# Loading x already laid out as channels by tokens, instead of transposing it on TensorE

## The diff under test

The host also hands in `xT`, x as channels by tokens. SyncE loads it straight into `xT_all` in five column ranges (128, 128, 256, 256 and 264 tokens). ScalarE scales each range in place by g1. TensorE's transposes of x, their evictions and the waits that guarded their PSUM banks are gone. The plain tiles of x are still loaded, for the squares. The order of the first loads changes, a small exponential is put at ScalarE's start, and the second projection tile's first part no longer waits for transposes.

```diff
+XCUT = [0, P, 2 * P, 4 * P, 6 * P, TOKENS]
+XPART = [0, 1, 2, 2, 3, 3, 4, 4, 4]
...
+            def load_xT(c):
+                own = slice(XCUT[c], XCUT[c + 1])
+                sp.dma_start(xT_all[:, :, own], a["xT"][:, :, own]).then_inc(xT_in[c], 16)
+
+            def load_wqkv(i):
+                sp.dma_start(wqkv[:, 2 * i:2 * i + 2, :], a["wqkv"][:, 2 * i:2 * i + 2, :]).then_inc(wqkv_in[i], 16)
+
+            sp.dma_start(g1[:, :], a["g1"]).then_inc(g1_in, 16)
+            load_xT(0)
+            load_wqkv(0)
             load_x(0, 0, P, x_in)
+            for i in range(1, 4):
+                load_wqkv(i)
+            load_xT(1)
             sp.dma_start(cst[:, 0:K_MASK], a["cst"][:, 0:K_MASK]).then_inc(id_in, 16)
-            sp.dma_start(g1[:, :], a["g1"]).then_inc(g1_in, 16)
-            for i in range(4):
-                sp.dma_start(wqkv[:, 2 * i:2 * i + 2, :], a["wqkv"][:, 2 * i:2 * i + 2, :]).then_inc(wqkv_in[i], 16)
             load_x(1, 1, P, x_in)
             sp.dma_start(cst[:, K_MASK:], a["cst"][:, K_MASK:]).then_inc(cst_in, 16)
+            for c in range(2, 5):
+                load_xT(c)
             sp.dma_start(sinkb[:, :], a["sinks"].partition_broadcast(P)).then_inc(sinks_in, 16)
...
             for t in range(2, NT):
-                sp.wait_ge(xT_ps, 2 * t - 2)
                 sp.wait_ge(x_sq, t - 1)
                 load_x(t, t % 2, P if t < NPT else NDEC, x_in)
...
-            def evict_x(t, half):
-                act.wait_ge(xT_ps, 2 * t + 1 + half)
-                for k in range(4 * half, 4 * half + 4):
-                    o = A(xT_all[:, k, t * P:(t + 1) * P], PS[:, 6 if half else 7, (k % 4) * P:(k % 4 + 1) * P], ACT.Copy,
-                          scale=g1[:, k:k + 1])
-                o.then_inc(xs_ok, 1)
+            def scale_x(c):
+                act.wait_ge(xT_in[c], 16)
+                for k in range(KD):
+                    xk = xT_all[:, k, XCUT[c]:XCUT[c + 1]]
+                    o = A(xk, xk, ACT.Copy, scale=g1[:, k:k + 1])
+                    if k % 4 == 3:
+                        o.then_inc(xs_ok, 1)
...
-            evict_x(0, 0)
-            evict_x(0, 1)
+            scale_x(0)
             square_x(0)
+            scale_x(1)
             evict_qkv(0)
-            evict_x(1, 0)
-            evict_x(1, 1)
             square_x(1)
             evict_q(0)
             for t in range(1, NT):
                 b = t - 1
                 if t + 1 < NT:
                     square_x(t + 1)
-                    evict_x(t + 1, 0)
-                    evict_x(t + 1, 1)
+                    if XPART[t + 1] > XPART[t]:
+                        scale_x(XPART[t + 1])
                 softmax(b)
                 evict_qkv(t)
...
+            pe.wait_ge(mem0, 7)
+            qkv(0, range(KD))
+            qkv(1, range(FIRST))
             pe.wait_ge(id_in, 16)
-            pe.wait_ge(mem0, 7)
-            pe.wait_ge(x_in[0], 16)
-            turn_x(0, 0)
-            turn_x(0, 1)
-            qkv(0, range(KD))
-            turn_x(1, 0)
-            turn_x(1, 1)
-            qkv(1, range(FIRST))
             turn_qk(0)
             for t in range(1, NT):
                 scores(t - 1)
-                if t + 1 < NT:
-                    turn_x(t + 1, 0)
-                    turn_x(t + 1, 1)
                 qkv(t, range(FIRST, KD))
```

More of the change, by code:

```diff
@@ L308, in build @@
         x_rstd = sem("x_rstd")
-        xT_ps = sem("xT_ps")
+        xT_in4 = sem("xT_in4")
         xs_ok = sem("xs_ok")
@@ L437, in build @@
         yp_in = [sem("yp_in%d" % i) for i in range(4)] + wxy_in + x_in2
-        YP_IN = [0, 0, 0, 0, 64, 64, 48, 48, 64]
+        YP_IN = [16, 16, 16, 16, 64, 64, 48, 48, 64]
+        xT_in = yp_in[0:4] + [xT_in4]
         o_out = [sem("o_out0"), sem("o_out1"), id_in]
@@ L860, in evict_qkv @@
                 A(v_all[0:NDEC, t + 1, :], PS[96:96 + NDEC, 4, ATTN + KV - 3 * DQ:DQ], ACT.Copy, scale=r8).then_inc(v_ok, 1)
+            act.wait_ge(mem0, 7)
+            A(warm[:, :], mhalf[:, :], ACT.Exp)
             act.wait_ge(g1_in, 16)
-            act.wait_ge(mem0, 7)
             def square_x(t):
@@ L1589, in _ @@
             MM, TR = nc.tensor.matmul, nc.tensor.transpose
[L1591 to L1601, removed]
             def scores(b):
@@ L1618, in qkv @@
                     if k % 4 == 0:
-                        pe.wait_ge(xs_ok, 2 * t + 1 + k // 4)
+                        pe.wait_ge(xs_ok, 2 * XPART[t] + 1 + k // 4)
                     if t == 0 and k % 2 == 0:
@@ L1645, in values @@
                 pe.wait_ge(ptd_ok, b + 1)
-                pe.wait_ge(xs_ok, 2 * min(b + 2, NT - 1) + 2)
                 if b >= 1:
@@ L1658, in turn_qk @@
                 pe.wait_ge(rot_ok, t + 1)
-                pe.wait_ge(xs_ok, 2 * min(t + 1, NT - 1) + 1)
                 if t >= 1:
@@ L2057, in layout @@
     ck, cv = n["cache_k_win"][0], n["cache_v_win"][0]
+    x = np.concatenate([n["x_prompt"][0], n["x_sample"][:, 0]], 0)
     out = {
-        "x": np.concatenate([n["x_prompt"][0], n["x_sample"][:, 0]], 0),
+        "x": x, "xT": tiles(x.T),
         "cst": cst, "payload": pay, "g1": n["ln1_g"][0].reshape(KD, P).T, "g2c": n["ln2_g"][0].reshape(KD, P).T, "gna": gna,
```

## The computation

```python
def rmsnorm(x, g):
    xf = x.astype(jnp.float32)
    y = xf * lax.rsqrt(jnp.mean(xf * xf, axis=-1, keepdims=True) + EPS)
    return (y * g.astype(jnp.float32)).astype(x.dtype)

def in_proj(x, ln_g, w_in):
    B, T, _ = x.shape
    u = rmsnorm(x, ln_g) @ w_in
    q, k, v, xl, yg = jnp.split(u, SPLITS, axis=-1)
    return (q.reshape(B, T, N_HEADS, HEAD_DIM), k.reshape(B, T, N_KV_HEADS, HEAD_DIM),
            v.reshape(B, T, N_KV_HEADS, HEAD_DIM), xl, yg)
...
def merge_and_ffn(x, attn, lru_h, yg, gn_attn, gn_lru, w_out, ln2_g, w_rg, b_rg, w_re, b_re, wg, wu, wd):
    lru_out = jax.nn.gelu(yg) * lru_h
    m = jnp.concatenate([rmsnorm(attn, gn_attn), rmsnorm(lru_out, gn_lru)], axis=-1)
    x = x + m @ w_out
    B, T, D = x.shape
    f = hier_moe(rmsnorm(x, ln2_g).reshape(B * T, D), w_rg, b_rg, w_re, b_re, wg, wu, wd)
    return x + f.reshape(B, T, D)
```

## Baseline

| | before |
|---|---|
| median of 3 runs | 826.24 us (826.08 to 828.62) |
| time of the profiled execution | 825.75 us |
| its span | 822.9 us |
| mean granted TensorE clock | 0.947 of full |
| TensorE matmul busy | 747.6 us (91%) |
| VectorE / ScalarE / GpSimd busy | 396.3 / 226.1 / 219.2 us |
| moved by DMA | 172.78 MB, mean 210 GB/s |

### Its profile

The page is one execution under the profiler, slowest core; times in us unless marked ns, Lnnn a source line. Parts: engine busy times, 40 slices in busy tenths (PEclk is TensorE's granted clock), DMA queues, the critical chain, the costliest instruction groups (busy, mean ns, idle before and its releaser), DMA issues.

```text
span 822.9 us, 11675 instructions
## 1 busy us (share of the span) xinstructions
PE 747.6 (91%) x4323; PEld 365.6 (44%) x4323; DVE 396.3 (48%) x1079; ACT 226.1 (27%) x549; POOL 219.2 (27%) x258
## 2 busy tenths in 40 slices
PE   6899999679999998999999915999999999999866
PEld 3666666436666664555555511323223232233322
DVE  0555655646284674567665563233333333222258
ACT  2756676511415235312111200111111111111123
POOL 1001100010111211122332257455544454431111
PEclk9999999778999998999999956999999999999978
DMA  9300120040101001577321766899999999999387
GB/s 326 142 27 26 41 103 1 5 157 1 40 18 58 0 1 51 211 268 298 127 78 52 272 256 200 334 409 421 410 416 412 417 414 415 417 414 406 139 335 283
DMA packets 32168, 172.78 MB, mean 210 GB/s; under 512 B 8915, under 2 KB 10123, under 8 KB 21850
## 3 DMA queue, kind: packets, MB, share of 16 engines
q1 hardware_dynamic: 21954, 153.30, 46.9%
q0 software_dynamic: 9632, 17.39, 5.8%
q10 hardware_dynamic: 528, 1.36, 0.5%
HBM read 154.90 MB, written 27.50 MB: 222 GB/s over the span
## 4 chain that ended last, share of the span: by engine, by line
PE 79%; DVE 8%; issue 5%; DMA 3%; ACT 3%; POOL 0%; DVEq 0%; SPq 0%; ACTq 0%; POOLq 0%
PE PS L1910 21%; PE PS L1926 10%; PE PS L1624 7%; PE PS L1761 6%; PE PS L1769 6%; PE PS L1745 4%; PE PS L1736 4%; PE PS L1625 3%; PE PS L1653 2%; PE PS L1725 2%; PE PS L1609 2%; DMA BIG<-ypair 2%; PE PS L1809 1%; PE PS L1640 1%; PE PS L1947 1%
## 5 line engine op out<-in xcount | busy, mean ns | idle before, releaser
L1910 PE MATMUL PS<-BIG,RD 128*32 128x512 f32 x1536 | 172.6, 602 | 22.5 <-DVE RD L1522 21.0
L1910 PEld LDWEIGHTS PS<-BIG,RD 128*32 128x32 f32 x1536 | 48.6, 111 | 128.9 <-issue 128.9
L759 POOL DMA_INDIRECT RD<-xtab,rot x96 | 96.8, 1008 | 30.3 <-issue 29.4
L1926 PE MATMUL PS<-BIG,RD 128*32 128x512 f32 x672 | 86.8, 592 | 0.0
L1500 DVE SCALAR_TENSOR_TENSOR RD<-RD,PS 128x256 f32<-128x256 f32 x25 | 10.5, 421 | 129.4 <-ACT RD L1001 129.4
L1624 PE MATMUL PS<-BIG 128*128 128x512 f32 x128 | 66.8, 604 | 3.8 <-DMA BIG<-in_wqkv 2.2
L1001 ACT ACTIVATE RD<-PS 128x256 f32<-128x256 f32 x25 | 9.6, 385 | 194.5 <-PE PS L1910 188.0
L783 POOL DMA_INDIRECT ypair<-RD,pids x25 | 25.9, 1034 | 131.1 <-DVE RD L1516 116.5
L1745 PE MATMUL PS<-BIG 128*128 128x344 f32 x192 | 58.8, 468 | 0.0
L1761 PE MATMUL PS<-BIG 128*128 128x512 f32 x128 | 58.2, 598 | 0.0
L1769 PE MATMUL PS<-BIG 128*128 128x512 f32 x128 | 57.7, 595 | 0.0
(11 more groups left out here) (293 smaller groups left out, 1051.8 us busy)
## 6 DMA issues: line engine op xcount, KB each, us to landing
BIG<-in_wexp SPq DMA_DIRECT2D x33, 2048.0 KB, 19.7
BIG<-in_wexp SPq DMA_DIRECT2D x29, 1024.0 KB, 23.6
BIG<-ypair SPq DMA_DIRECT2D x8, 1024.0 KB, 8.9
xin<-in_x SPq DMA_DIRECT2D x13, 512.0 KB, 4.0
BIG<-in_wxy SPq DMA_DIRECT2D x4, 1024.0 KB, 4.7
xin<-in_wexp SPq DMA_DIRECT2D x4, 1024.0 KB
BIG<-x2d SPq DMA_DIRECT2D x1, 4096.0 KB
out_y<-RD SPq DMA_DIRECT2D x8, 512.0 KB, 3.7
```

The source lines that it names most:

```text
L759: pool.indirect_dma_start(xg[:, p3, j * CHUNK_D:(j + 1) * CHUNK_D], None, xtab.rearrange("t (q e) -> (t q) e", q=NQ), bass.IndirectOffsetO ...
L1910: o = MM(PS[own, 2 + p2, :], xgT[:, p2, at:at + STRIP], wgu[expert(n, j) % NG][:, k * 512:(k + 1) * 512], start=(k == 0), stop=(k == KD - 1))
L1926: o = MM(PS[own, 5 + half, :], hT[:, p2, k, own], wdn[expert(n, j) % ND][:, at:at + 512], start=(k == 0), stop=(k == KF - 1))
```

## A guess before measuring

The prediction took TensorE as the limit, without idle time from about 30 to 143 us. A start later by 9.5 us less 6.1 us of transposes gave about +3.5 us: 829.8 us, range 824.5 to 835.0.

## Measured

Run time went up by 0.67%.

The changed kernel takes 832.09 us (median of 10 runs, 827.22 to 837.15) against 827.01 us (median of 10, 823.06 to 829.25): ratio 1.0067, 95% interval 1.0039 to 1.0095. It is slower by 5.1 us. The profiled execution took 831.49 us, its span is 829.3 us.

The account below looks back on a forecast made before the run.

Parts of the forecast that it names:

- The delay of the loads: Second copy of x, 4.2 MB queued ahead of the sinks and tile 2 of x at 403 GB/s: 10.5 us more.
- The strongest case against the forecast: Tile 2's landing at 28.34 us was a tail of few engines; added bytes delay it only 4 us, time about 823 us.
- The cost of the start: Late loads hold back tile 0's softmax; second scores start near 54.5 us instead of 45.01 us, +9.5 us, TensorE idling meanwhile.
- the 2 us of slack that it gave the transposes of E: Transposes of E, begun at 38.26 us before the change, had 2 us of slack; they would end some 9 us later.
- The saving of the transposes: Seven groups of x transposes leave the loop, six in periods that TensorE fills: 6 x 1.02 = 6.1 us off the path.
- ScalarE's scaling in place: Scaling moves into ScalarE's wait for the maxima; 256-column passes take about 3 us every second tile, which just fits.
- The sum: Start cost less transposes saved: +9.5 - 6.1 = about +3.5 us, later stages shifting with it.

## Afterwards

### Why the prediction was right, and which terms were off

**The main cause.** The kernel became slower by 5.1 us (832.09 against 827.01 us, ratio 1.0067, interval 1.0039 to 1.0095) because x is read a second time, and two small loads on which the first attention tile waits, the sinks and tile 2 of x, were queued behind those 4.2 MB. With only the order of the queue changed, so that both stand ahead of the last three ranges of the copy, the same kernel took 817.45 us, 14.6 us less, and was faster than the kernel before (ratio 0.9904, interval 0.9875 to 0.9934). With either of the two moved alone it took 832.87 and 833.67 us, no gain. Of the 14.6 us, 11.7 us are there when the last attention scores start (144.71 against 156.39 us). The two gates cover each other: in the changed kernel the softmax of tile 0 is free to start, by both, within 0.2 us, at 45.02 us.

**The delay of the loads.** The forecast was 4.2 MB at 403 GB/s, 10.5 us, hence the sinks at 29.5 us and tile 2 of x at 39 us. They landed at 31.02 and by 40.48 us, 11.84 and 12.1 us later than before. This step held; its size was 1.3 us too small for the sinks. Most of that is the cutting: the last three ranges come in pieces of 1024 bytes, and the queue then moved 351 GB/s (22 to 29 us). With these ranges in one load, in pieces of 3 KB, it moved 396 GB/s and the sinks landed at 29.90 us, 1.1 us earlier. The strongest case against the forecast, that the old landing of tile 2 at 28.34 us was only a tail into which the bytes would fit, did not hold: it moved by more than the bytes' time. The Trainium skill, page "DMA: Bandwidth & Descriptors", section "Queues, rings and completion order", says that descriptors are consumed in ring order on each engine; the trace agrees, a load of 4 KB landing 11.84 us later behind 4.2 MB.

**The cost of the start.** The second scores were forecast at 54.5 us, 9.5 us late, and came at 56.88 us, 11.87 us late. This is the term that was mis-sized, by 2.4 us. The forecast followed the load of tile 2 alone from its landing to the softmax and put that at 43 us. Less the 2 us of slack that it gave the transposes of E, this makes about 9 us by its own steps, where it wrote 9.5. The softmax came at 45.02 us: 1.5 us of the difference from the load's landing, 0.3 us from the scaling of 256 columns (3.28 us against "about 3") and 0.2 us from a wait for the maxima.

The chain that ended last does not run through that load but through the sinks and through a fall of TensorE's clock, which the forecast left out. Before, the eviction of the first projection had waited for TensorE and not for the sinks. Timeline of ScalarE, and chain of waits, of the kernel before:

```profile
21.18 0.69 ACT L852 ACTIVATE RD<-PS,stat 128x512 f32<-128x512 f32 x1 [10.69 <-PE PS L1625]
...
27.50 2.00 PE PS L1609 x16
```

After, it waited for the sinks and started at 32.00 us, 10.8 us later. TensorE had idled 12.56 us before its second projection tile, and the two first parts of that tile took 5.5 us, from 33.25 to 38.74 us, against 2.8 us before (23.56 to 26.38 us). With the transposes of q and k behind them (0.79 against 0.45 us) this is 3.0 us, of which 1.1 us came back because no eviction of x stands ahead of that tile any more. The first scores so start at 40.20 us instead of 27.50 us: 10.8 + 3.0 - 1.1 = 12.7 us late, and the second, with one tile's transposes less in between, 12.70 - 0.83 = 11.87 us. TensorE does not idle between them. The granted clock from 29 to 40 us was 0.53, close to 0.5, the level of 1.2 GHz.

The two paths run side by side and do not add up. The last part of E was normalised at 50.74 us, about 0.9 us before TensorE came to it (an estimate from its transposes, 50.13 to 51.88 us). So without the fall of the clock the second scores would have come about 1 us earlier and not 3 us, because tile 2 of x was as late. The Trainium skill, page "TensorE: Matmul & The Clock Gate", section "What's actually happening", says that the throttled state is the default and that activity releases it; the trace agrees, the same matmuls taking 0.86 us a pair again once the first scores had run.

**The saving of the transposes.** Six periods of 1.02 us, 6.1 us, were forecast; six times 0.83 us, 5.0 us, came. The transposes are gone in full, but the projection's first pair of matmuls, which now follows the scores directly, takes 1.05 us in the chain instead of 0.86 us: 1.02 - 0.19 = 0.83. The seventh group, between the first scores and the second, is in the cost of the start. ScalarE's scaling in place fitted into its idle time, as forecast: the period is 16.60 us in tiles with and without it.

**The sum.** 11.87 - 5.0 = 6.9 us at the last scores, against 3.5 us forecast; the median then shows 5.1 us. Of the 6.9 us, 0.7 are gone when the recurrent branch starts (185.3 against 179.1 us) and 1.4 more when the output projection starts (328.8 against 324.0 us); the profiled spans differ by 6.4 us at the end. These later shifts of 1 to 2 us are of the size of the runs' own spread and their cause was not separated; the granted clock from 150 to 300 us was 0.93 in the changed kernel's profile and 0.91 in that of the kernel before.

**In the reordered kernel** (both loads ahead) the lead over the kernel before at the last scores is 4.8 us, as the transposes explain, and the median's 9.5 us is more than that. In its profiled execution the granted clock from 310 to 330 us is 1.00, against 0.80 and 0.86 in the kernel before. The other executions point the same way. The mean granted clock of an execution has a median of 0.957 over its 10 runs and 0.948 over the 23 of the kernel before, and in both kernels executions with a higher clock tend to be faster. A straight line through these 33 runs, with one slope for both kernels, gives 0.52 us less for each 0.001 of clock and puts the reordered kernel 5.4 us (95% interval 4.1 to 6.7) below the other at equal clock. By this estimate about 4 us of the 9.5 go with the clock, and the rest is the transposes. No run held the clock fixed, and why the order of two loads at the start goes with a higher clock 300 us later stays open.

### What to carry to other kernels

When a transpose on an engine is replaced by a second copy from memory, cost the copy at its place in the queue: list every small load that is issued behind it, and what first waits for each. Two loads late by the same time hide each other, so that moving one shows nothing; move both before giving the idea up. A saving of 0.8 us in each of six tiles is worth little against 12 us at the start, and is kept almost entirely (4.8 of 5.0 us) once the bulk of the copy stands behind what is needed first.

### What the runs showed of the hardware

- One queue moved 351 GB/s while it loaded the copy of x in pieces of 1 KB, and 396 GB/s in pieces of 3 KB, over the same 7 us (22 to 29 us) in which no engine computes. The second figure is from one execution.
- Issuing a load took long while the queue was busy. SyncE spent 6.51 us on issuing tile 1 of x, with no wait before it in the program (0.63 us in the kernel before), and 7.3 us on two ranges of the copy, so that the sinks were only issued at 21.70 us, against 5.54 us. Chain of waits of the changed kernel:

```profile
6.66 6.51 SPq L489
...
14.29 3.25 SPq L494
17.58 4.08 SPq L494
```

- After 12.56 us without a matmul, and in the kernel with the sinks moved alone after 6.66 us, TensorE came back at half its pace: 5.5 us for work that takes 2.8 us, and 3.87 us for transposes that take 1.75 us. The length of the idle time alone does not tell the cost. With the sinks moved alone TensorE came back at half its pace after only 3.06 us (2.07 us for a pair of matmuls at 24.22 us, granted clock 0.53 from 24.2 to 30.4 us), and with both loads moved, after 3.45 us, at nearly full pace (1.13 us for the same pair, granted clock 1.00). With tile 2 of x moved alone, after 12.99 us, the first part took 2.9 us but the second 1.4 us, against 2.6 us in the changed kernel.
